# Second-layer expert rows of a two-layer decoder: one gather for both tables, and the weighted sum on TensorE

### What does this kernel compute?

```python
def peer_channel_mixer(h, w_q, sub_keys, u, v):
    q = (hf @ w_q).astype(jnp.float32).reshape(n_tok, PEER_HEADS, 2, PEER_HALF)
    sub = jnp.einsum('thpc,hpkc->thpk', q, sub_keys.astype(jnp.float32))
    top_s, top_i = lax.top_k(sub, PEER_TOPK)
    ...
    best_s, best_pos = lax.top_k(cand_s, PEER_TOPK)
    expert_idx = jnp.take_along_axis(cand_i, best_pos, axis=-1)
    gates = jax.nn.softmax(best_s, axis=-1)
    def token_block(args):
        xb, idx, g = args
        act = jnp.einsum('cd,ced->ce', xb, u[idx], preferred_element_type=jnp.float32)
        a = (g * jax.nn.gelu(act, approximate=False)).astype(xb.dtype)
        return jnp.einsum('ce,ced->cd', a, v[idx])
```

### What was edited?

The `u` and `v` rows of the second layer lie side by side in one table of 2,048 f32 a row, and one indirect DMA for each pick brings both into one of 10 slots of 8 KB a partition. The dot is as before, but writes its product beside the slot. Gelu and weights are computed for two picks at a time. ScalarE writes the pick's 128 weights on the diagonal of a 128 x 128 matrix (4 in rotation), and TensorE multiplies it with the `v` half of the slot in two f32 matmuls of 512 columns, which accumulate in two PSUM banks over all 128 picks; a slot is free after its product. The routing of the later heads stands at other picks. The loads of the next stage's first weights wait for the 32nd dot. The slots are no longer cleared: the gathers that fill each slot first skip no row. The same holds for the three slots of the far tokens in the first layer.

```diff
--- before.py
+++ after.py
@@ -57,7 +57,9 @@
 PAIR = 2 * QUAD
 GROUP = 4
 ROWS_GROUP = 2
-ROWS_HELD = 12
+ROWS_HELD = 10
+BATCH = 2
+DIAGONALS = 4
 PER_STORE = 2
...
@@ -681,7 +683,7 @@
         a = self.a
         wq, u, v = a["peer_wq"][layer], a["peer_u"], a["peer_v"]
         if span.by_rows:
-            self.expert_rows(layer, span, wq, a["peer_u_rows"], a["peer_v_rows"], next_src)
+            self.expert_rows(layer, span, wq, a["peer_rows"], next_src)
...
-            def clear(pool):
-                pool.wait_ge(Far.turned.sem, Far.turned.base + 2)
-                pool.memset(Far.rows[:], 0.0).then_inc(Far.cleared.sem, 1)
 
...
-                    pool.wait_ge(Far.cleared.sem, Far.cleared.base + 1)
...
-        order = [("u", s) for s in range(TOPK)]
-        for h in range(1, PH):
-            for s in range(TOPK):
-                order += [("u", h * TOPK + s), ("v", (h - 1) * TOPK + s)]
-        order += [("v", (PH - 1) * TOPK + s) for s in range(TOPK)]
-        at = {row: n for n, row in enumerate(order)}
+        batches = picked // BATCH
...
-            qT = t("qT", [P, PH, 2 * P])
+            QT = 3
+            qT = t("qT", [P, QT, 2 * P])
...
-            rows = t("expert_row", [P, ROWS_HELD, D])
+            rows = t("expert_row", [P, ROWS_HELD, 2 * D])
...
-            y = t("y_rows", [P, 2, D])
-            junk = t("junk_rows", [P, D])
+            diagonals = t("diagonals", [P, DIAGONALS, P])
+            product = t("row_product", [P, 2, D])
...
+            asked_bank, scored_bank, turned_bank, sum_bank = bank[0:2], bank[2:4], bank[4:6], bank[6:8]
+            norm = self.norm_parts(f"p{layer}", 3 + layer, h, None, span, ctx, bank, xn=product[:, 0:1, :], squared=True, whole=True)
...
-            def landing(eng, kind, s):
-                n = at[kind, s]
-                r = landed[n % ROWS_HELD]
-                eng.wait_ge(r.sem, r.base + 16 * (n // ROWS_HELD + 1))
-
-            def row(kind, s):
-                return rows[:, at[kind, s] % ROWS_HELD, :]
+            def landing(eng, s):
+                r = landed[s % ROWS_HELD]
+                eng.wait_ge(r.sem, r.base + 16 * (s // ROWS_HELD + 1))
+
+            def row(s, part):
+                return rows[:, s % ROWS_HELD, part * D:(part + 1) * D]
+
+            at = {12: ("sums", 1), 15: ("places", 1), 18: ("index", 1), 24: ("unit", 4), 28: ("unit", 5),
+                  34: ("sums", 2), 38: ("places", 2), 42: ("index", 2), 50: ("unit", 6), 56: ("unit", 7),
+                  62: ("sums", 3), 68: ("places", 3), 74: ("index", 3)}
+            soft = {24: 1, 48: 2, 80: 3}
+            gates_at = {(s + BATCH - 1) // BATCH: g for s, (what, g) in at.items() if what == "index"}
...
                     self.load_rest(sp, PH, wq)
+                    sp.wait_ge(dotted.sem, dotted.base + 2 * TOPK)
                     self.load_first(sp, PH, next_src)
 
                 @block.gpsimd
                 def _(pool):
-                    pool.memset(rows[:], 0.0).then_inc(cleared.sem, 1)
-                    pool.wait_ge(cleared.sem, cleared.base + 1)
-                    for n, (kind, s) in enumerate(order):
-                        if kind == "u" and s % per_group == 0:
+                    for s in range(picked):
+                        if s % per_group == 0:
                             pool.wait_ge(indexed.sem, indexed.base + s // per_group + 1)
-                        if n >= ROWS_HELD:
-                            before, b = order[n - ROWS_HELD]
-                            used = dotted if before == "u" else summed
-                            pool.wait_ge(used.sem, used.base + b + 1)
-                        pool.indirect_dma_start(rows[:, n % ROWS_HELD, :], None, u_rows if kind == "u" else v_rows,
+                        if s >= ROWS_HELD:
+                            pool.wait_ge(summed.sem, summed.base + s - ROWS_HELD + 1)
+                        pool.indirect_dma_start(rows[:, s % ROWS_HELD, :], None, rows_src,
                                                 bass.IndirectOffsetOnAxis(index[:, s:s + 1], 0),
-                                                bounds_check=LAST_ROW, oob_is_err=False).then_inc(landed[n % ROWS_HELD].sem, 16)
+                                                bounds_check=LAST_ROW, oob_is_err=False).then_inc(landed[s % ROWS_HELD].sem, 16)
...
-                        act.activation(qT[:, k, :], asked_bank[k % 2][:, 0:2 * P], ACT.Copy).then_inc(asked_out.sem, 1)
+                        if k >= QT:
+                            act.wait_ge(scored.sem, scored.base + k - QT + 1)
+                        act.activation(qT[:, k % QT, :], asked_bank[k % 2][:, 0:2 * P], ACT.Copy).then_inc(asked_out.sem, 1)
...
-                    def gelu(h):
-                        head = slice(h * TOPK, (h + 1) * TOPK)
-                        act.wait_ge(dotted.sem, dotted.base + (h + 1) * TOPK)
-                        act.activation(acts[:, head], acts[:, head], ACT.Gelu).then_inc(gelued.sem, 1)
+                    def gelu(b):
+                        two = slice(b * BATCH, (b + 1) * BATCH)
+                        act.wait_ge(dotted.sem, dotted.base + (b + 1) * BATCH)
+                        act.activation(acts[:, two], acts[:, two], ACT.Gelu).then_inc(gelued.sem, 1)
+
+                    def diagonal_of(b):
+                        act.wait_ge(weighed.sem, weighed.base + b + 1)
+                        for s in range(b * BATCH, (b + 1) * BATCH):
+                            if s >= DIAGONALS:
+                                act.wait_ge(summed.sem, summed.base + s - DIAGONALS + 1)
+                            act.activation(diagonals[:, s % DIAGONALS, :], self.ident[:], ACT.Copy,
+                                           scale=weight[:, s:s + 1]).then_inc(diagonal.sem, 1)
 
...
+                        if k == 5:
+                            gate(0)
                     scored_to_sbuf(PH - 1)
-                    self.split_hi(act, None, PH)
-                    for h in range(PH):
-                        if h % U == 0:
-                            gate(h // U)
-                        gelu(h)
-                    self.squares(act, span, junk, lambda act, m: act.wait_ge(added.sem, added.base + 2))
+                    for b in range(batches):
+                        gelu(b)
+                        if b:
+                            diagonal_of(b - 1)
+                        if b in gates_at:
+                            gate(gates_at[b])
+                        if b == batches // 2:
+                            self.split_hi(act, None, PH)
+                    diagonal_of(batches - 1)
+                    self.squares(act, span, rows[:, 0, 0:D], lambda act, m: act.wait_ge(added.sem, added.base + 2))
 
                 @block.vector
                 def _(dve):
                     def dot(s):
-                        landing(dve, "u", s)
-                        dve.scalar_tensor_tensor(row("u", s), row("u", s), 1.0, h_rows[:], ALU.mult, ALU.mult,
+                        landing(dve, s)
+                        if s >= 2:
+                            dve.wait_ge(dotted.sem, dotted.base + s - 1)
+                        dve.scalar_tensor_tensor(product[:, s % 2, :], row(s, 0), 1.0, h_rows[:], ALU.mult, ALU.mult,
                                                  accum_out=acts[:, s:s + 1]).then_inc(dotted.sem, 1)
...
                         slots = slice(g * per_group, (g + 1) * per_group)
+                        past = slice(ROWS_HELD if g == 0 else g * per_group, (g + 1) * per_group)
                         if g == 0:
                             dve.wait_ge(self.counter("skips_landed").sem, 16)
-                        ch.link(dve, dve.tensor_scalar(picks[:, 1, slots], picks[:, 1, slots], self.skips[:, 1:2], None, ALU.add))
+                        ch.link(dve, dve.tensor_scalar(picks[:, 1, past], picks[:, 1, past], self.skips[:, 1:2], None, ALU.add))
                         dve.scalar_tensor_tensor(index[:, slots], picks[:, 0, slots], float(NKEY), picks[:, 1, slots],
                                                  ALU.mult, ALU.add).then_inc(indexed.sem, 1)
...
-                    def weigh(h):
-                        head = slice(h * TOPK, (h + 1) * TOPK)
-                        dve.wait_ge(gelued.sem, gelued.base + h + 1)
-                        dve.tensor_tensor(weight[:, head], acts[:, head], best[:, h, :], ALU.mult).then_inc(weighed.sem, 1)
-
-                    def add_row(s):
-                        if s < 0:
-                            return
-                        landing(dve, "v", s)
-                        dve.wait_ge(weighed.sem, weighed.base + s // TOPK + 1)
-                        to, by = y[:, s % 2, :], weight[:, s:s + 1]
-                        if s < 2:
-                            dve.tensor_scalar(to, row("v", s), by, None, ALU.mult).then_inc(summed.sem, 1)
-                        else:
-                            dve.wait_ge(summed.sem, summed.base + s - 1)
```

(135 more changed lines are left out.)

### Where does the old version spend its time?

How to read it: one execution, slowest core, us unless ns; L and a number is a source line. 1 busy time by engine, 2 the same in 40 slices (tenths; PEclk the granted TensorE clock), 3 DMA queues, 4 the chain that set the end, 5 groups by cost and what they waited for, 6 DMA issues and landing times. The chain is left out here.

```text
span 1912.0 us, 23951 instructions; the slowest of 8 cores (1839.3 to 1912.0 us)
## 1 busy us (share of the span) xinstructions
PE 1306.3 (68%) x9146; PEld 1223.9 (64%) x9146; DVE 1387.3 (73%) x2439; ACT 662.0 (35%) x868; POOL 711.1 (37%) x507
## 2 busy tenths in 40 slices
PE   5999999989899995998988898896766000000003
PEld 5996999989899995998988896565556000000002
DVE  2465578889798974865776775668857988887776
ACT  4334343334587752432343344435432000000003
POOL 0000034554434430233332330000234888888882
PEclk9998887999999997999999999998878555555556
DMA  6224338889779998999999992245136555555552
GB/s 221 103 96 154 114 142 272 274 293 311 262 262 311 323 322 295 315 321 312 299 305 321 330 331 107 95 138 200 64 133 237 153 161 154 161 158 159 165 161 89
DMA packets 127954, 412.20 MB, mean 216 GB/s; under 512 B 29408, under 2 KB 63840, under 8 KB 101984
## 3 DMA queue, kind: packets, MB, share of 16 engines
q1 hardware_dynamic: 66272, 242.81, 38.0%
q0 software_dynamic: 61568, 167.87, 28.4%
HBM read 443.59 MB, written 34.08 MB: 250 GB/s over the span
## 5 line engine op out<-in xcount | busy, mean ns | idle before, releaser
L268 DVE TENSOR_TENSOR w_lo<-raw,w_hi 128x2048 fp32r<-128x2048 f32 x133 | 313.3, 2356 | 181.8 <-ACT w_hi L260 141.9
L292 PE MATMUL acc_pu<-h_hi_p,w_lo 128*128 128x256 f32 (+1 forms) x1152 | 338.2, 294 | 0.0
L260 ACT ACTIVATE w_hi<-raw 128x2048 fp32r<-128x2048 f32 x133 | 254.2, 1912 | 237.8 <-DMA raw<-in_peer_v 148.3
L415 PE MATMUL acc_e<-ident,xn_e 128*128 128x128 f32 x32 | 7.1, 415 | 429.6 <-DVE xn_e L397 429.6
L415 PEld LDWEIGHTS acc_e<-ident,xn_e 128*128 128x128 f32 x32 | 6.5, 224 | 430.7 <-DVE xn_e L397 430.7
L290 PE MATMUL acc_pu<-h_hi_p,w_hi 128*128 128x256 f32 (+1 forms) x768 | 229.8, 299 | 17.8 <-DVE w_lo L268 17.8
L727 POOL DMA_INDIRECT far_expert_row<-in_peer_v,far_index x64 | 128.4, 2006 | 298.5 <-DVE x_rest L756 245.1
L290 PE MATMUL y<-a_hi,w_hi 128*128 128x256 f32 x688 | 201.9, 294 | 52.5 <-DVE w_lo L268 36.0
L292 PEld LDWEIGHTS acc_pu<-h_hi_p,w_lo 128*128 128x128 f32 x1152 | 231.8, 201 | 0.0
L291 PE MATMUL acc_pu<-h_lo_p,w_hi 128*128 128x256 f32 (+1 forms) x768 | 226.4, 295 | 0.0
L976 DVE SCALAR_TENSOR_TENSOR expert_row<-expert_row,h_rows 128x1024 f32<-128x1024 f32 x128 | 155.4, 1222 | 62.2 <-DMA expert_row<-in_peer_u_rows,expert_index 62.2
(11 more groups left out here) (423 smaller groups left out, 3348.6 us busy)
## 6 DMA issues: line engine op xcount, KB each, us to landing
raw<-in_peer_u SPq DMA_DIRECT2D x64, 1024.0 KB, 9.8
raw<-in_peer_v SPq DMA_DIRECT2D x64, 1024.0 KB, 21.3
raw<-in_peer_wq SPq DMA_DIRECT2D x16, 1024.0 KB, 6.1
expert_acts<-acts_ring POOLq DMA_DIRECT2D x64, 256.0 KB, 10.6
expert_gates<-sub POOLq DMA_DIRECT2D x8, 2048.0 KB, 15.8
sub<-expert_acts SPq DMA_DIRECT2D x15, 1024.0 KB, 20.0
a_gate<-expert_gates SPq DMA_DIRECT2D x15, 1024.0 KB, 28.7
raw<-in_a_w_in SPq DMA_DIRECT2D x12, 1024.0 KB, 5.5
```

The lines of the kernel that those rows point to most:

```text
L260: act.activation(self.hi(k), self.raw[:, c % RAW, :], ACT.Copy).then_inc(self.hi_ready, 1)
L268: eng.tensor_tensor(self.lo(k), self.raw[:, c % RAW, :], self.hi(k).bitcast(F32), ALU.subtract).then_inc(self.lo_of[c][0], 1)
L292: return pe.matmul(out, llo, rhi, start=False, stop=last)
L415: last = pe.transpose(bank[k][:, m * P:(m + 1) * P], xn[:, at + m, k * P:(k + 1) * P], self.ident[:])
```

### How long did it take before?

| | us |
|---|---|
| time, median of 3 (lowest, highest) | 1911.47 (1907.27, 1943.18) |
| profiled execution, its own time | 1913.78 |
| span of the slowest core (core 6) | 1912.0 |
| span of cores 0, 2 | 1872.2, 1895.7 |
| span of cores 4, 6 | 1889.1, 1912.0 |
| span of cores 1, 3, 5, 7 | 1870.6, 1892.2, 1852.4, 1839.3 |
| core 6, busy PE, DVE, ACT, POOL over the span | 1306.3, 1387.3, 662.0, 711.1 |

### What was expected?

The prediction took core 2's DMA transfers in the second layer's row stage as the bound: start 1435 + transfers 371 + last steps 6 + tail 31 = 1843 us, range 1805 to 1885 us.

### What happened to the run time?

Faster: a run takes 7.0% less time than it did.

The kernel after the change takes 1789.86 us (median of 4 executions, 1771.32 to 1866.63); the kernel before took 1915.22 us in the same comparison. The ratio is 0.9302, with a 95% interval of 0.9184 to 0.9421: 7.0% faster. The ratio is taken over the fast executions alone, since in some executions, of either kernel, part of the cores get a lower TensorE clock and the time is longer (here 1866.63 us), and so it is not the quotient of the two medians. The profiled execution took 1771.32 us.

What follows compares the result with a forecast made beforehand.

Steps and rivals of the forecast that it cites:

- on the full cores the transfers were the limit before: Row stage, second layer: cores 0 and 2 gather all rows, their DMA engines 0.90 to 0.96 busy at 317 to 349 GB/s.
- cores that skip rows end the stage 255 us after its start, and core 6 near 1740 us: Second layer's row stage: core 6 starts at 1455 us, takes 255 us, then its 32 us tail.
- TensorE's 1.87 us a pick: Row stage: TensorE gets 1,024 f32 columns for each pick at full clock, 239 us in all.
- VectorE's other work beside the dots: Row stage: some 60 us of routing stays on VectorE beside 128 dots of about 160 us.
- core 2 becomes the slowest: After the change core 2, which gathers all rows, ends last, near 1843 us.
- it moves its 139 MB at 375 GB/s in 371 us: Core 2's row stage: 134 MB of gathers and 5 MB of gate weights, with half as many, longer rows.
- core 2 enters the stage at 1435 us: Core 2's first gather issue in the second layer's row stage, taken from the profile before: 1435.1 us.
- my own stage: Core 2's row stage as forecast: 371 us of transfers plus 6 us for last dot, gelu, diagonal and product.
- The way to a slower kernel: Row stage: TensorE's clock stays at 0.50, products cost 3.74 us a pick, core 6 ends near 1975 us; slower 0.04.

### Why the kernel is 7% faster, and why the prediction missed its size

The prediction was 1843 us, 1805 to 1885, faster. The direction is right; the time is 15 us below the range.

**The main cause.** In the kernel before, the cores that skip rows ended last, and two engines held their row stage, one close behind the other. GpSimd issued its 256 gathers one each 1.65 us and waited for VectorE for only 4.2 us (core 6: 425 us). VectorE needed 2.5 us for the dot and the add of a pick, and its routing. With the gathers merged and the adds left on VectorE the stage takes 368 us on such a core and the kernel 1861.5 us, with VectorE busy for 352 of the 368 us. With the adds on TensorE and two gathers kept it takes 401.5 us and the kernel 1895.7 us, with GpSimd back to back. Only both together give 265 us, and the kernel 1789.9 us, against 1930.1 us of the kernel before on the chip of these two runs and 1915.2 us on that of the change. Then the cores that gather all rows end last, where the transfers set the pace.

The two limits are not independent: an issue of GpSimd that begins while VectorE reads two tiles ends only 0.86 us after that pass. This made 92 of the 344 us of issuing on core 6 before, and 59 of 311 us with the adds moved to TensorE and two gathers kept. A smaller gain comes ahead of the stage: without the clearing of the slots a pass of VectorE that the first gather depends on takes 0.75 us and not 8.27 us. Of the other parts (the routing at other places, ten slots of 8 KB instead of twelve of 4 KB, the later loads of weights) no run shows the share.

**That on the full cores the transfers were the limit before: partly wrong.** I named VectorE's passes, GpSimd's issues and the DMA share of 0.90 to 0.96 on the cores that gather every row, and took the transfers as these cores' limit. GpSimd's issuing was the nearer limit there as well: on core 2 it spread its 256 issues over 422 us and waited for VectorE for 25.6 us of them:

```profile
POOL expert_row L930 <- DVE expert_row L976: 20.3, 21, 12.0
...
POOL expert_row L930 <- DVE y_rows L1024: 5.3, 7, 3.4
```

With the adds off VectorE and two gathers kept the stage of core 2 still takes 393 us. A DMA share of 0.96 was no proof that the DMA engines set the pace.

**That cores that skip rows end the stage 255 us after its start, and core 6 near 1740 us: right, the second in part by luck.** Core 6 took 265 us and its span is 1738.4 us. It entered the stage 12 us earlier than I had counted and took 10 us longer, and the two cancel; 7.5 us of the earlier start are the clearing, at which I had put nothing. The main term was TensorE's 1.87 us a pick; the trace shows 3.70 us for the products of two picks, 1.85 us. VectorE's other work beside the dots took 45 us and not 60, which changed nothing, as VectorE was not the limit.

**That core 2 becomes the slowest: right. That it moves its 139 MB at 375 GB/s in 371 us: too slow.** This is the smaller of the two terms that were mis-sized. The engines moved 384 to 421 GB/s with a share of 1.00 to 1.01, and the whole stage took 353 us where I had 377: 24 us. I had extrapolated from 349 GB/s at a share of 0.96 and allowed 3% for longer rows. Whether the length of the row makes the difference, or that the queues were never empty, stays open: with 4 KB rows, 359 to 392 GB/s were seen at shares of 0.96 to 1.01, but with GpSimd as the limit. I tried no kernel with 4 KB rows and full queues. The Trainium skill's page "DMA: Bandwidth & Descriptors", section "Where 436 GB/s comes from", puts the ceiling of the SBUF ports at 435 GB/s and the limit of the HBM at about 358 GB/s for each core, half of a stack's 716 GB/s. The trace agrees with the first (421 GB/s) and goes beyond the second, and the measurement decides; from 1600 to 1700 us of their own spans core 0 moved 422 GB/s, and cores 1 and 3 moved 126 and 129 GB/s.

**That core 2 enters the stage at 1435 us: the step that failed most, 49 us.** It was the time of one execution in which core 2's clock was 0.82 from 200 to 700 us. After the change it entered at 1386 us with a clock of 0.93 there, and with only the first layer's part of the change made at 1387.5 us, at 0.98. With that part alone core 2 spans 1818.5 to 1847.6 us in 12 executions, and the kernel before 1811.9 to 1851.1 us in 12 of 13, not the 1896 us from which I counted. After the change core 2's span goes with its mean clock in the same way: 1769.5 us at 0.927, 1791.0 and 1785.1 us at 0.91, 1864.8 us at 0.813. VectorE's scaling pass ahead of the stage began at 1354.7 us on core 2 and not at 1399.2 us. These 44.5 us follow the clock of the one execution from which I counted and are no effect of the change, as far as runs that do not set the clock can show it. The clearing left out is worth 7.5 us more, and about 3 us were lost between that pass and the first gather. The rows had a sign of the clock: core 2 stood at a mean of 0.789 and core 6 at 0.831 in the same profile.

49 us here and 24 us of the stage make the 73 us between 1843 and the 1769.5 us of the profiled core. The start is what put the forecast outside its range: with the start of 1435 us and the measured stage the sum is 1819 us, inside it; with the start of 1386 us and my own stage it is 1794 us, outside.

**The way to a slower kernel: did not happen.** I had feared that TensorE stays at half clock in spite of the products. Core 2's granted clock is 0.75 from 1400 to 1450 us and 0.93 to 1.00 from 1500 us on; the matmuls take 592 ns in the median and 1222 ns at most. On core 6, where TensorE is the limit, it is 0.99 to 1.00 from 1543 us on. The page "TensorE: Matmul & The Clock Gate" of the Trainium skill, section "Part 1: The HAM clock gate", has half rate as the default that activity releases; the trace agrees, since in the kernel before TensorE rested in this stage and stood at 0.50.

### What carries over to other kernels?

Where two engines are nearly equal limits of a stage, undoing or doing one half of a change says little about the whole: here each half, made with the small parts of the change but without the other half, is worth 34 us (the adds on TensorE) and 69 us (the single gather) on their chip, and the whole 125 us on its own. Read from the waits whether an engine ever waits; an engine that issues back to back is a limit even at 80% busy, since the time between its issues counts. Then ask of each issue whether it is longer than its shortest form, and what ran beside it. And before the start or end of one core is used as a term, look at the clock that it was granted in that execution and compare it with the other cores.

### What did the runs show of the hardware?

- Gathers of 128 rows of 8 KB, ten slots in rotation, moved 421 GB/s on one core over 100 us (core 2, 1600 to 1700 us), with 13.6 us from issue to landing in the median.
- An indirect gather of 128 rows costs GpSimd 0.99 us, and 0.3 us before the next. It takes longer when it is issued while VectorE runs a pass over two inputs in SBUF: it then ended 0.86 us after that pass in the median (core 6 of the kernel before, 210 issues, 1.42 us in the mean, against 1.01 us for the other 46). In the kernel with one gather and VectorE's adds the same holds on core 4 (108 issues, 0.86 us, 1.25 us in the mean, against 0.99 us for the other 20). So the longest stand behind the longest pass: the 3.11 us issue of core 6 after the change began with 2.25 us of a pass over 2,048 columns still to run.
- A clearing of 128 x 12,288 f32 by GpSimd (10.34 us) held a VectorE scaling of 128 x 1,024 f32 for 8.27 us, on all eight cores of both kernels that clear the slots; in the three that do not, it took 0.75 us.
- Gathers that skip rows cost GpSimd no less: from the first issue to the last, 256 of them took 377 us on core 2, which skips none, and 389 us on core 6, which skips half (two gathers a pick, TensorE adding).
